# Four of the last eight down pieces, each sent as 88 rows and 40 rows

## The chip, the core and the metric

The kernel runs on one core of a Trainium2 chip. The metric is the device time of one execution in microseconds; a smaller one is better. The engines named below are TensorE (PE; its weight loads are listed as PEld), VectorE (DVE), ScalarE (ACT), GpSimd (POOL) and SyncE (SP), which in this kernel issues nearly all transfers from the chip's memory. The transfers themselves are carried by the core's 16 DMA engines.

## The reference, cut to what matters

Two layers run one after the other over 256 tokens of 1024 features, all in float32. The first is a gated delta rule beside a latent attention, followed by a feed-forward block; the second a state-space branch beside a sliding-window attention, followed by a mixture of 64 experts. The change touches the very end of the mixture:

```python
def expert_block(args):
    xb, e = args
    hid = jax.nn.silu(xb @ w_gate_e[e]) * (xb @ w_up_e[e])
    return hid @ w_down_e[e]
...
return jnp.zeros_like(h2).at[tok].add(ys * wt[:, None].astype(ys.dtype))
```

`w_down_e[e]` has 256 x 1024 elements, 1 MB. The result of the mixture is added to the residual, and that is the output.

## The kernel before, in words

The experts are handled in 20 rounds (`GROUPS`), four or three experts in a round; the last round has the experts 60 to 63. In a round TensorE multiplies the gathered tokens by the gate matrices and by the up matrices of the round's experts, turns the hidden values (`turn`), multiplies them by the down matrices (`out_of_hidden`, line 1441) into a PSUM bank, ScalarE copies this to `y_slot`, TensorE scatters the rows back to their tokens with a selection matrix (`scatter`, line 1416), and VectorE adds that to `xT` (`scattered`). After the last round SyncE stores `xT` in four parts (line 1605).

A matrix of an expert lies in SBUF as 128 partitions of 2048 floats. SyncE issues its loads in the order of use, one transfer to a matrix, and each load waits until TensorE has read what was in its place. The down matrices of the last round are cut by columns into quarters of 512 floats: quarters 0 and 1 come as one transfer of 512 KB to an expert (line 1595), quarters 2 and 3 as one transfer of 256 KB to an expert and quarter (line 1600). So the last eight loads are the pieces of quarter 2 for the experts 60, 61, 62, 63 and then those of quarter 3, each with 128 rows of 2 KB. They wait for nothing.

Each transfer adds 16 to a semaphore when it has landed. The four pieces of quarter 2 share `last_down_landed2` and those of quarter 3 `last_down_landed3`; TensorE waits for 16 x 4 on the first before it multiplies quarter 2 (line 1481) and on the second before quarter 3 (line 1485). In between it scatters the first half. Behind the eight loads SyncE has only the four stores, each of which waits for VectorE.

The instructions of each engine are in a fixed order written out by hand; nothing is planned at run time. In the trace the places of the experts 60, 61, 62 and 63 have the names `con_sb`, `scratch`, `ring` and `ring`.

Of the kernel before, what the change touches and what calls it, by code (L numbers as in the profile page):

```python
# [25 lines left out]
P = 128  # L26
# [32 lines left out]
OWN_IN = [GROUP] + [OWN] * len(OVER_ROUNDS) + [GROUP] * 3  # L59
GROUPS = len(OWN_IN)  # L60
# [52 lines left out]
def own_experts(r):  # L113
    return range(FIRST_OF[r], FIRST_OF[r + 1])
# [10 lines left out]
UNIT_OF = {(name, e): n for n, (name, r, e) in enumerate(EXPERT_UNITS)}  # L125


def build(nc, A, out):
    ctx = ExitStack()
    with ctx:  # L130
        sems = {}

        def S(name):

            if name not in sems:
                sems[name] = ctx.enter_context(nc.semaphore(name))
            return sems[name]
# [204 lines left out]
        def turn_in_places(u):  # L342

            return u - len(GUESTS) if u > GUESTS[-1] else u

        def place_of(u):

            return over_slots[1 - GUESTS.index(u)] if u in GUESTS else expert_slots[turn_in_places(u) % SLOTS]
# [102 lines left out]
        def _(pe):  # L451
# [953 lines left out]
            def scatter(r, n):  # L1405
                if n == 0:
                    pe.wait_ge(S("selw_ready"), r + 1)
                if r == GROUPS - 1 and n >= 2:
                    pe.wait_ge(bank_free("down", r, n), used("down", r, n))
                elif n % 2 == 0:  # L1410
                    pe.wait_ge(bank_free("down", r, n // 2), used("down", r, n // 2))
                b = new("scatter", r, n)
                pe.wait_ge(bank_free("scatter", r, n), used("scatter", r, n) - 1)
                for j in range(2):
                    d = n * 2 + j
                    m = mm(b[:, j * SEQ:(j + 1) * SEQ], y_slot[:, d * P:(d + 1) * P], selw[:, :],  # L1416
                           start=True, stop=True)
                m.then_inc(product_ready, 1)
# [12 lines left out]
            def out_of_hidden(r, n):  # L1431
                if n == 0:
                    pe.wait_ge(bank_free("turn", r), used("turn", r))
                b = new("down", r, n)
                pe.wait_ge(bank_free("down", r, n), used("down", r, n) - 1)
                quarters = slice(n, n + 1) if r == GROUPS - 1 and n >= 2 else slice(2 * n, 2 * n + 2)
                wide_ = (quarters.stop - quarters.start) * 256
                for f in range(2):
                    for j in range(GROUP):
                        w = expert_weights("w_down_e", r, j).rearrange("p (q f m) -> p q f m", q=4, f=2)  # L1440
                        m = mm(b[j * CAP:(j + 1) * CAP, 0:wide_], hidT[:, f, j * CAP:(j + 1) * CAP],  # L1441
                               w[:, quarters, f, :], start=(f == 0), stop=(f == 1),
                               tile_position=(0, j * CAP))
                m.then_inc(product_ready, 1)
# [33 lines left out]
            for e in own_experts(GROUPS - 1):  # L1478
                pe.wait_ge(*place_landed(UNIT_OF["w_down_e", e]))
            out_of_hidden(GROUPS - 1, 0)  # L1480
            pe.wait_ge(S("last_down_landed2"), 16 * OWN_IN[GROUPS - 1])
            out_of_hidden(GROUPS - 1, 2)
            scatter(GROUPS - 1, 0)
            scatter(GROUPS - 1, 1)
            pe.wait_ge(S("last_down_landed3"), 16 * OWN_IN[GROUPS - 1])
            out_of_hidden(GROUPS - 1, 3)
            scatter(GROUPS - 1, 2)
            scatter(GROUPS - 1, 3)
# [5 lines left out]
        def _(sp):  # L1494
# [18 lines left out]
            def early_experts(first, last):  # L1513

                for u in range(first, last):
                    if u == 2:
                        sp.wait_ge(product_ready, made("gates2", 0, "one"))
                        sp.wait_ge(S("yz"), TT * SSD_GROUPS)
                    if u == 6:
                        sp.wait_ge(S("gates2_joined"), 8)  # L1520
                    name_, _, e_ = EXPERT_UNITS[u]
                    sp.dma_start(place_of(u), A[name_][e_]).then_inc(place_landed(u)[0], 16)
# [42 lines left out]
            def columns(a, first, n):  # L1565
                return a[:, 512 * first:512 * (first + n)]
# [30 lines left out]
                    sp.dma_start(place_of(u), A[name][e]).then_inc(place_landed(u)[0], 16)  # L1597
            for q in (2, 3):
                for e in own_experts(GROUPS - 1):
                    sp.dma_start(columns(place_of(UNIT_OF["w_down_e", e]), q, 1), columns(A["w_down_e"][e], q, 1))\  # L1600
                        .then_inc(S(f"last_down_landed{q}"), 16)
            for n in range(4):
                part = slice(2 * n, 2 * n + 2)
                sp.wait_ge(bank_free("scatter", GROUPS - 1, n), used("scatter", GROUPS - 1, n))
# [1740 lines left out]
```

## Time and profile before

| | us |
|---|---|
| median of three runs | 1431.27 (1430.47 to 1432.03) |
| the profiled execution | 1430.8 |
| its span, first to last instruction | 1429.1 |
| TensorE busy | 1366.8 (96%) |
| VectorE busy | 733.1 (51%) |
| GpSimd busy | 401.1 (28%) |
| ScalarE busy | 324.8 (23%) |

The span is the time from the first to the last recorded instruction; the execution is 1.7 us longer. Busy shares are averages over the whole span. The change lies in the last 30 us of it, and for that stretch the views by time say more than the page: the chain of waits, the timeline, and the busy time in short windows.

### The profile page before, as it was taken

The page shows a single profiled execution, that of the slowest core. Times are in us where ns is not written, and L with a number is a line of the kernel's source. Part 1 is how long each engine was busy: PE and PEld are TensorE (multiplying, and loading weights), DVE is VectorE, ACT ScalarE, POOL GpSimd, SP SyncE. Part 2 cuts the span into 40 slices and gives each one's busy share as a digit, 9 for nine tenths or more (in the row PEclk, how much of TensorE's full clock was granted, in tenths as well). Part 3 has the DMA queues.
Part 4 walks back from the last instruction along what each step waited for, and adds up shares of the span by engine and source line. Part 5 has one row for each costly group of instructions (what it writes and reads, how often), then busy time and mean ns, then how long its engine had stood idle before and what let it go on. Part 6 is the DMA issues. An engine that isn't in the chain of part 4 may idle for free.

```text
span 1429.1 us, 27551 instructions
## 1 busy us (share of the span) xinstructions
PE 1366.8 (96%) x11366; PEld 1158.3 (81%) x11366; DVE 733.1 (51%) x1665; ACT 324.8 (23%) x732; POOL 401.1 (28%) x318
## 2 busy tenths in 40 slices
PE   9999999999999999999999999999999998888877
PEld 8978999998899999998888999998666655565544
DVE  3838675341588895668844664544332322222212
ACT  1153311330111111212555540102111111111110
POOL 1516651530388888330001334820000000000000
PEclk9999999999999999999999999999999999999999
DMA  8443534234444445444433445667999999999997
GB/s 343 154 169 133 189 96 163 90 109 156 148 170 159 146 150 216 140 174 147 177 118 139 157 148 194 264 247 292 426 424 425 424 426 425 426 424 427 424 427 314
DMA packets 60843, 349.39 MB, mean 244 GB/s; under 512 B 12872, under 2 KB 13992, under 8 KB 22192
## 3 DMA queue, kind: packets, MB, share of 16 engines
q1 hardware_dynamic: 57408, 339.13, 60.8%
q10 hardware_dynamic: 2960, 6.40, 1.3%
q8 instruction: 91, 1.49, 0.4%
q0 software_dynamic: 352, 2.11, 0.4%
q14 instruction: 32, 0.26, 0.0%
HBM read 396.43 MB, written 1.51 MB: 278 GB/s over the span
## 4 chain that ended last, share of the span: by engine, by line
PE 83%; DMA 7%; DVE 4%; issue 2%; ACT 1%; SPq 1%; POOL 1%; ACTq 0%; DVEq 0%; POOLq 0%
PE bank L584 20%; PE bank L505 15%; PE bank L1393 8%; PE bank L1044 4%; PE bank L519 4%; PE bank L1441 4%; PE bank L1427 4%; PE bank L1416 4%; PE bank L1242 3%; DMA ring<-w_down_e_dram 3%; DMA spare<-w_up_e_dram 2%; DMA work<-w_down_e_dram 2%; PE bank L632 2%; PE bank L771 1%; PE bank L727 1%
## 5 line engine op out<-in xcount | busy, mean ns | idle before, releaser
L2284 DVE TENSOR_TENSOR xT<-xT,bank 128x512 f32<-128x512 f32 (+2 forms) x102 | 64.7, 640 | 228.6 <-PE bank L1416 184.0
L505 PE MATMUL bank<-work,ring 128*128 128x256 f32 x704 | 153.6, 379 | 0.0
L505 PEld LDWEIGHTS bank<-work,ring 128*128 128x128 f32 x704 | 133.4, 190 | 18.8 <-issue 1.0
L1393 PE MATMUL bank<-work 128*32 128x256 f32 x1008 | 128.1, 389 | 19.2 <-issue 14.9
L584 PE MATMUL bank<-hT,ring 128*128 128x128 f32 x832 | 103.4, 276 | 1.3 <-DVE work L2275 1.2
L1393 PEld LDWEIGHTS bank<-work 128*32 128x32 f32 x1008 | 64.2, 112 | 48.7 <-issue 31.2
L584 PEld LDWEIGHTS bank<-hT,ring 128*128 128x128 f32 x832 | 98.0, 192 | 6.5 <-issue 4.4
L1393 PE MATMUL bank<-ring,work 128*32 128x256 f32 x560 | 81.7, 422 | 10.8 <-issue 7.1
L505 PE MATMUL bank<-hT,ring 128*128 128x256 f32 x384 | 85.0, 380 | 1.3 <-DVE work L2275 1.3
L1416 PEld LDWEIGHTS bank<-selw,work 128*128 128x128 f32 x320 | 57.5, 189 | 30.8 <-issue 24.6
L505 PEld LDWEIGHTS bank<-hT,ring 128*128 128x128 f32 x384 | 72.1, 190 | 11.4 <-issue 2.0
L1416 PE MATMUL bank<-selw,work 128*128 128x256 f32 x320 | 79.8, 392 | 0.0
L1427 PEld LDWEIGHTS bank<-work 128*128 128x128 f32 x608 | 70.8, 192 | 7.8 <-issue 7.8
L1427 PE MATMUL bank<-work 128*128 128x128 f32 x608 | 76.0, 278 | 0.0
L1621 POOL TENSOR_TENSOR sq<-ring 128x512 f32<-128x512 f32 x8 | 11.1, 1382 | 228.2 <-DMA ring<-w_gates_dram 139.7
L1621 POOL TENSOR_TENSOR spare<-ring 128x512 f32<-128x512 f32 x25 | 32.6, 1302 | 148.5 <-PE bank L584 65.0
L1624 POOL TENSOR_TENSOR ring<-ring 128x512 f32<-128x512 f32 x53 | 73.2, 1381 | 0.0
L2284 DVE TENSOR_TENSOR con_sb<-con_sb,bank 128x128 f32<-128x128 f32 x111 | 31.9, 287 | 77.1 <-PE bank L584 61.3
L2244 ACT ACTIVATE work<-bank 128x256 f32<-128x256 f32 x76 | 29.2, 384 | 168.9 <-PE bank L1427 168.9
L2275 DVE SCALAR_TENSOR_TENSOR work<-bank,col_sb,work 128x255 f32<-128x255 f32 (+1 forms) x144 | 62.7, 477 | 2.5
L1393 PE MATMUL bank<-hT,work 128*32 128x256 f32 x256 | 62.7, 402 | 0.0
L1393 PEld LDWEIGHTS bank<-ring,work 128*32 128x32 f32 x560 | 39.1, 121 | 27.8 <-issue 16.1
(478 smaller groups left out, 3068.5 us busy)
## 6 DMA issues: line engine op xcount, KB each, us to landing
work<-w_up_e_dram SPq DMA_DIRECT2D x34, 1024.0 KB, 26.1
work<-w_down_e_dram SPq DMA_DIRECT2D x31, 1024.0 KB, 26.2
work<-w_gate_e_dram SPq DMA_DIRECT2D x25, 1024.0 KB, 26.6
ring<-w_up_dram SPq DMA_DIRECT2D x22, 1024.0 KB, 4.8
ring<-w_gate_e_dram SPq DMA_DIRECT2D x22, 1024.0 KB, 26.3
ring<-w_gates_dram SPq DMA_DIRECT2D x20, 1024.0 KB, 4.9
ring<-w_down_e_dram SPq DMA_DIRECT2D x19, 1024.0 KB, 26.3
ring<-w_up_e_dram SPq DMA_DIRECT2D x13, 1024.0 KB, 26.4
```

The source lines that it names most:

```text
L505: m = mm(b[:, j * SEQ:(j + 1) * SEQ], w[:, k, j * P:(j + 1) * P], tile(k), start=(k == 0), stop=(k == kt - 1))
L519: m = mm(b[:, t * 256:(t + 1) * 256], src[:, k, t * P:(t + 1) * P], w[:, k, :], start=(k == 0), stop=(k == KD - 1))
L584: m = mm(bank_[:, place * P:(place + 1) * P], still[:, k, :], moving[:, k, :], start=(k == 0), stop=(k == KH - 1))
L1044: m = mm(bs[n][:, place * P:(place + 1) * P], w[:, k, :], x[:, k, :], start=(k == 0), stop=(k == KB - 1))
L1393: m = mm(b[j * CAP:(j + 1) * CAP, 0:HIDDEN], xg[:, k, j * CAP:(j + 1) * CAP], w[:, k, :], start=(k == 0), stop=(k == KD - 1), tile_positio ...
L1416: m = mm(b[:, j * SEQ:(j + 1) * SEQ], y_slot[:, d * P:(d + 1) * P], selw[:, :], start=True, stop=True)
L1427: m = mm(b[:, j * P:(j + 1) * P], h2_tok[:, t, (n * 2 + j) * P:(n * 2 + j + 1) * P], sel[:, t, :], start=(t == 0), stop=(t == TT - 1))
L1441: m = mm(b[j * CAP:(j + 1) * CAP, 0:wide_], hidT[:, f, j * CAP:(j + 1) * CAP], w[:, quarters, f, :], start=(f == 0), stop=(f == 1), tile_p ...
L1621: nc.gpsimd.tensor_tensor(s[0], w["A21"], w["A22"], ALU.add).then_inc(S(name + "_summed"), 1)
L1624: nc.gpsimd.tensor_tensor(w["A21"], w["A11"], w["A21"], ALU.subtract).then_inc(S(name + "_summed"), 1)
L2275: return v.scalar_tensor_tensor(out=dst, in0=a, scalar=scalar, in1=b, op0=op0, op1=op1)
L2284: return v.tensor_tensor(dst, a, b, ALU.add)
```

## The change

The pieces of the experts with an even number, 60 and 62, are issued as two transfers, of the rows 0 to 87 and of the rows 88 to 127; the pieces of 61 and 63 stay whole. Quarter 2 and quarter 3 have six transfers each in place of four, and TensorE waits for 16 x 6. Nothing else differs.

```diff
-            pe.wait_ge(S("last_down_landed2"), 16 * OWN_IN[GROUPS - 1])
+            pe.wait_ge(S("last_down_landed2"), 16 * 6)
             out_of_hidden(GROUPS - 1, 2)
             scatter(GROUPS - 1, 0)
             scatter(GROUPS - 1, 1)
-            pe.wait_ge(S("last_down_landed3"), 16 * OWN_IN[GROUPS - 1])
+            pe.wait_ge(S("last_down_landed3"), 16 * 6)
             out_of_hidden(GROUPS - 1, 3)
...
             for q in (2, 3):
                 for e in own_experts(GROUPS - 1):
-                    sp.dma_start(columns(place_of(UNIT_OF["w_down_e", e]), q, 1), columns(A["w_down_e"][e], q, 1))\
-                        .then_inc(S(f"last_down_landed{q}"), 16)
+                    to_, from_ = columns(place_of(UNIT_OF["w_down_e", e]), q, 1), columns(A["w_down_e"][e], q, 1)
+                    for rows in (slice(0, 88), slice(88, P)) if e % 2 == 0 else (slice(0, P),):
+                        sp.dma_start(to_[rows, :], from_[rows, :]).then_inc(S(f"last_down_landed{q}"), 16)
```

## Rows read from the trace of the kernel before

**Rows 1.** Page, busy tenths in 40 slices of the span, TensorE and DMA engines.

```profile
PE   9999999999999999999999999999999998888877
...
DMA  8443534234444445444433445667999999999997
```

**Rows 2.** Chain of waits, 1416 to 1430: start us, us, what.

```profile
1410.64 11.77 DMA ring<-w_down_e_dram
...
1422.45 1.07 PE bank L1441 x16
1423.52 1.94 PE bank L1416 x8
...
1425.48 0.69 DVE xT L2284
```

**Rows 3.** Timeline, TensorE: start, us, operation, in brackets the idle time before.

```profile
1416.31 0.59 PE L1441 MATMUL bank<-con_sb,work 128*32 128x512 f32 x1 [2.37 <-DMA ring<-w_down_e_dram]
...
1418.59 0.40 PE L1441 MATMUL bank<-con_sb,work 128*32 128x256 f32 x1 [0.36 <-DMA ring<-w_down_e_dram]
...
1419.60 1.99 PE L1416 MATMUL bank<-selw,work 128*128 128x256 f32 x8
...
1422.45 0.40 PE L1441 MATMUL bank<-con_sb,work 128*32 128x256 f32 x1 [0.86 <-DMA ring<-w_down_e_dram]
```

**Rows 4.** Windows: length, busy time by engine, PEclk, DMA share, GB/s.

```profile
1410.00:1412.00 2.00, 1.92 (x29) 1.52 (x31) 0.00 (x0) 0.00 (x0) 0.00 (x0) 1.00 1.03 410
1412.00:1414.00 2.00, 1.41 (x22) 0.58 (x14) 0.97 (x3) 0.02 (x1) 0.00 (x0) 1.00 1.04 412
1414.00:1416.00 2.00, 0.00 (x0) 0.00 (x0) 0.73 (x3) 0.37 (x1) 0.00 (x0) 1.00 0.76 300
1416.00:1418.00 2.00, 1.69 (x16) 0.49 (x16) 0.00 (x0) 0.00 (x0) 0.00 (x0) 1.00 0.57 221
1418.00:1420.00 2.00, 1.64 (x22) 0.80 (x19) 0.00 (x0) 0.86 (x2) 0.00 (x0) 1.00 0.55 207
1420.00:1420.50 0.50, 0.50 (x4) 0.45 (x3) 0.00 (x0) 0.12 (x1) 0.00 (x0) 1.00 0.41 156
1420.50:1421.00 0.50, 0.50 (x5) 0.42 (x4) 0.17 (x1) 0.00 (x0) 0.00 (x0) 1.00 0.14 37
1421.00:1421.50 0.50, 0.50 (x3) 0.19 (x1) 0.50 (x1) 0.00 (x0) 0.00 (x0) 1.00 0.05 8
```

**Rows 5.** DMA view, 1419 to 1422, in 40 slices; queues: packets, MB, share.

```profile
GB/s 218 218 219 219 191 219 191 191 191 382 191 191 164 164 191 191 164 164 137 109 82 82 55 0 0 27 0 27 0 0 27 0 0 27 27 27 27 27 0 0
...
q8 instruction: 1, 0.02, 2.0%
```

**Rows 6.** Page and DMA view of the whole span: instruction queue, router load.

```profile
q8 instruction: 91, 1.49, 0.4%
...
work<-w_rt_dram SPq DMA_DIRECT2D x1, 288.0 KB, 2.9
```

**Rows 7.** Timeline of SyncE's issues of line 1600, then that line's groups.

```profile
1401.75 0.44 SPq L1600 DMA_DIRECT2D con_sb<-w_down_e_dram  x1
1402.24 2.89 SPq L1600 DMA_DIRECT2D scratch<-w_down_e_dram  x1
1405.17 2.15 SPq L1600 DMA_DIRECT2D ring<-w_down_e_dram  x2
1407.36 1.05 SPq L1600 DMA_DIRECT2D con_sb<-w_down_e_dram  x1
...
1409.55 2.15 SPq L1600 DMA_DIRECT2D ring<-w_down_e_dram  x2
...
L1600 SPq DMA_DIRECT2D ring<-w_down_e_dram x4: 1047/1052/1060, 1405.2 to 1410.6; - x4
```

**Rows 8.** Waits of SyncE, 1400 to 1430: us in total, times, longest.

```profile
SPq L1605 <- DVE xT L2284: 13.4, 4, 9.8
```

## The prediction

> **What bounds the kernel now.** I read the page's slices first [rows 1]. From slice 29 on the DMA engines are busy nine tenths and more, and from slice 34 on TensorE, full until then, falls to eight and seven tenths: the last part streams expert weights, and TensorE waits for them. Then the chain of waits over the last 14 us [rows 2]: the last of the eight down pieces, issued at 1410.64, lands 11.77 us later, at 1422.41. Behind it stand 1.07 us of matmuls, 1.94 us of scatter and VectorE's 0.69 us, and then the store, which this view leaves out: 6.6 us from the landing to the end at 1429.1, none of it touched by the change. So only one time matters, that of the last landing, and before it the landing of the third quarter.
>
> The timeline gives the two waits on which the diff works [rows 3]: TensorE was idle 0.36 us before the matmuls of 1418.59 (quarter 2) and 0.86 us before those of 1422.45 (quarter 3). The third figure there, 2.37 us before 1416.31, is the wait for the pieces of the first half, which were issued earlier and which the change leaves as they are. Between the two waits TensorE works: four groups of quarter 2, then two scatters from 1419.60.
>
> What the last landing waits for is in the windows [rows 4]. Until 1414 the DMA share is 1.03 to 1.04, all sixteen engines. It is 0.57 in 1416 to 1418 and 0.55 in 1418 to 1420, that is 16 x 0.57 = 9 engines at most, though every piece goes to all partitions. So about half of the engines, the early ones, are through by 1416, and the others, the late ones, still have some 4 us of rows queued. From 1420.5 to 1421 the share is 0.14, two engines; after 1421.0 it is 0.05, one engine alone. The DMA view of 1419 to 1422 names a reason for the straggler [rows 5]: one packet of the instruction queue, 2.0% of 16 engines over 3 us, so 0.96 us on one engine; afterwards single 2 KB packets (27 GB/s in a slice) trickle to the end. The whole program has 91 such instruction packets [rows 6]. That the straggler is the engine with this packet is my reading; the view does not number the engines.
>
> **The change part by part.** Experts 60 and 62 have their quarter 2 and quarter 3 pieces sent as 88 and 40 rows. That is four more transfers, the same 2 MB, the same rows of 2 KB; and the two waits of TensorE count to 96 in place of 64, a constant, at no cost.
>
> *Issue.* SyncE issues the eight pieces between 1401.75 and 1411.70, mostly 1.05 us each and 0.04 us between them [rows 7]; the median over the line's main group is 1.052 us. Four more cost 4 x 1.09 = 4.4 us, so the last issue ends at 1416.1 and not at 1411.7. What hides it: a small transfer that is not queued behind others, the router's 288 KB, lands 2.9 us after issue [rows 6], so the last piece could be there at 1416.1 + 2.9 = 1419.0, 3.4 us before the landing of today. Behind these issues only the four stores stand on SyncE, and before the first of them it waited 9.8 us for VectorE [rows 8]; 4.4 us fit in that. So the issues cost nothing. No row shows the issue of a transfer of 88 or 40 rows: the nearest ones bound it at 0.44 us below and 2.89 us above (the first two issues of the line [rows 7]); I take 1.05, the duration of most of them, and keep 2.89 for a rival.
>
> *Where the rows go.* This is the unknown. A piece of 128 rows is 8 rows for each of sixteen engines; 88 and 40 are not multiples of sixteen. Shared out unevenly or by bytes over all sixteen, an engine's load stays within a row or two. Shared out in equal whole shares on fewer engines (88 = 11 x 8, 40 = 10 x 4), some engines carry twelve rows of a split piece, some none. What a row costs a late engine: in 1416 to 1418, 221 GB/s over 9.1 engines is 24.2 GB/s, so 2048 bytes take 85 ns. Four rows more on four pieces are 16 rows, 16 x 0.085 = 1.36 us later; eight rows fewer on four pieces are 32 rows, 2.7 us earlier.
>
> The gain has a ceiling: if both landings come early enough, TensorE becomes the bound and only its idle time goes, 0.36 + 0.86 = 1.22 us. The loss on this account is bounded by the 1.36 us. Between -1.22 and +1.36 I take zero. For the last landing to come earlier, every late engine has to be relieved, and there are about eight of those; the straggler too has to be. If the straggler keeps its eight rows, the landing stays at 1422.4. If it is relieved but another late engine carries twelve rows, that one, through at about 1421.0 today, is through at 1421.0 + 1.36 = 1422.4: the same time. Quarter 2 goes the same way at half the size (0.68 us), and its delay is covered, since the matmuls of quarter 2 and two scatters, 3.0 us from 1418.59 to 1421.6, leave 0.86 us before the last landing.
>
> Sum: the profiled execution took 1430.8 us, its span 1429.1 plus 1.7 around it; issue 0, last landing 0, so 1430.8. The median of the runs shown is 1431.27, 0.5 above that; carried over, 1431.3 us.
>
> **Rivals.**
> *Late engines carry more, the straggler among them.* 88 rows on eleven engines and 40 on ten would put twelve rows of a split piece on ten of the sixteen engines and none on five. If the engine of the instruction packet is one of the ten, the landing is at 1422.4 + 1.36: 1432.7 us. This is the slower side; it decides from the first row that the straggler carries beyond its eight. For it: 88 and 40 divide by no sixteen. Against: it depends on which engine the packet meets, and no view of the profile numbers them. The Trainium skill (DMA: Bandwidth & Descriptors, section "Why a DMA increments its semaphore by 16 and not by 1") says that a transfer runs on the largest number of engines up to sixteen that divides its row count, the lowest-numbered ones, which makes eleven and ten here. By that rule the time is 1431.3 or 1432.7, by where the straggler sits; no run so far shows it.
>
> *The late engines are relieved.* If the late half is just the part that is left out, both waits vanish: 1431.27 - 1.22 = 1430.0 us. For it: the imbalance is plainly there [rows 4]. Against: about eight late engines, and 88 + 40 in equal shares leaves five free at most; a late one that carries more undoes it.
>
> *Issue becomes the bound.* If an uneven transfer takes the 2.89 us of the slowest issue in place of 1.05, four more cost 4 x 2.93 = 11.7 us: the last issue ends at 1423.4, it lands 2.9 us later at 1426.3, and the end moves by 3.9 us to 1435.2. It decides once an added issue takes more than 1.05 + 3.4 / 4 = 1.9 us. Against: 2.89 stands once, directly behind a 0.44, and looks like a full queue.
>
> *The split does nothing*, since rows are dealt over all sixteen engines anyway: 1431.3, not to be told from the forecast by time, only by the windows.
>
> **How the numbers follow.** No change, by either road: 0.56 (1431.3). Late engines carry more: 0.24 (1432.7). Relieved: 0.12 (1430.0). Issue: 0.08 (1435.2). About 0.2%, 2.9 us, is what a measurement of this kernel can tell from no change. The first three cases all lie inside that, so "same" gets 0.89; slower 0.08, the issue case; faster 0.03, for something I did not see, as TensorE's idle time gives at most 1.22 us. The runs of before spread from 1430.5 to 1432.0, some 0.8 to each side; with this the first three cases reach from about 1429.6 to 1433.5, and the range leaves out the issue case and the tails.
>
> **What would show it.** Twelve issues at L1600's successor, ending near 1416: right on the issue; an issue of over 1.9 us: wrong. The DMA share after 1416: if it stays near 0.55 and one engine works alone at the end, the rows did not move or moved to no use; if it is higher between 1414 and 1418 and falls to nothing before 1421, the late engines were relieved. TensorE's idle time before the matmuls of quarter 3: 0.9 us for the forecast, 2.2 for the first rival, none for the second. The prediction is wrong if the last landing lies more than 3 us from 1422.4, or if the time changes while this landing does not.

## The result: 3.4 us slower, and the time is lost before the split pieces are needed

The median after the change is 1435.24 us (1434.26 to 1437.82, eight runs), against 1431.88 us (1430.47 to 1433.19, eight runs) for the kernel before beside it. The ratio is 1.0028, interval 1.0019 to 1.0037; like all ratios here it is estimated from all the runs, and is not the quotient of the medians (1.0023). The forecast was 1431.3, in a range up to 1433.5. Between the medians the change costs 3.4 us, where the sum had bounded a loss at 1.36.

The profiled execution of after took 1437.8 us, 2.6 over its median. The same kernel was therefore profiled a second time (1435.41 us, called the second profile below), and where the two differ both are given.

The slices of the page of after, TensorE and DMA engines, to be held against [rows 1], and its line of the queue that carries the loads (packets, MB, share):

```profile
PE   9999999999999999999999999999999988888776
...
DMA  8443424234445345444434445667999999999997
...
q1 hardware_dynamic: 57428, 339.13, 60.5%
```

The slices hardly differ from those of before: 3.4 us is a tenth of a slice, and a page cannot show it. The packet count can show something else. It was 57408 before, so 20 packets were added with no byte. Four whole pieces became four of 88 and four of 40 rows. If each engine that takes part in a transfer writes one packet to report its end, eleven and ten engines in place of sixteen make 4 x (11 + 10 - 16) = 20.

The Trainium skill (DMA: Bandwidth & Descriptors, section "Why a DMA increments its semaphore by 16 and not by 1") has a transfer run on the largest number of engines up to sixteen that divides its rows; the 20 packets agree with the eleven and ten which that gives.

SyncE's issues in after (start, us, line, tiles, count), and its wait behind them (us in total, times, longest):

```profile
1403.21 3.33 SPq L1602 DMA_DIRECT2D con_sb<-w_down_e_dram  x2
...
1413.69 3.47 SPq L1602 DMA_DIRECT2D ring<-w_down_e_dram  x3
```

```profile
SPq L1606 <- DVE xT L2285: 14.9, 4, 10.4
```

Twelve issues end at 1417.16, and behind them SyncE still waits 10.4 us for VectorE, as it waited 9.8 before [rows 8]. The first of them begins at 1403.21, in before at 1401.75 [rows 7]: this execution is 1.46 us late before the change has begun, and times are counted from that issue from here on.

The chain of waits at the end of after (start, us, what), which answers to [rows 2]:

```profile
1416.42 12.97 DMA ring<-w_down_e_dram
...
1429.43 1.07 PE bank L1441 x16
1430.50 1.94 PE bank L1416 x8
...
1432.46 0.69 DVE xT L2285
```

The last landing is at 1429.39, 26.18 us after the first issue; before it was 1422.41 - 1401.75 = 20.66. So it is 5.5 us later, and the 6.6 us behind it are what they were. The second profile, in the same view, and its first issue:

```profile
1402.06 2.85 SPq L1602 DMA_DIRECT2D con_sb<-w_down_e_dram  x2
...
1415.44 11.57 DMA ring<-w_down_e_dram
```

1427.01 - 1402.06 = 24.95, which is 4.3 us later than before. The profiled execution of before lay 1.1 us under the median of its eight runs, so 4.3 plus the 0.3 by which the first issue is later, less 1.1, is 3.5, near the 3.4 of the medians.

TensorE's timeline in after (idle time in brackets), against [rows 3], and then in the second profile:

```profile
1421.30 1.03 PE L1441 MATMUL bank<-con_sb,work 128*32 128x512 f32 x1 [5.09 <-DMA ring<-w_down_e_dram]
...
1429.43 0.40 PE L1441 MATMUL bank<-con_sb,work 128*32 128x256 f32 x1 [1.82 <-DMA ring<-w_down_e_dram]
```

```profile
1420.43 1.03 PE L1441 MATMUL bank<-con_sb,work 128*32 128x512 f32 x1 [5.46 <-DMA ring<-w_down_e_dram]
...
1427.06 0.40 PE L1441 MATMUL bank<-con_sb,work 128*32 128x256 f32 x1 [0.25 <-DMA ring<-w_down_e_dram]
```

Here is the place of the loss. TensorE starts on the first half 18.09 and 18.37 us after the first issue of the quarters, in before 1416.31 - 1401.75 = 14.56. That is 3.5 and 3.8 us later, of the 5.5 and 4.3 that the last landing loses, though the pieces of the first half are issued ahead of the change and none of them is split. The wait for quarter 2 is gone, and the wait for quarter 3, 0.86 us before, is 1.82 and 0.25. Taken together the two waits change by +0.60 and -0.97 us, which is little beside the 3.5 and 3.8; the rest is TensorE's slower clock, told in the last section.

The windows of after (length, busy time of PE, PEld, DVE, ACT, POOL, granted clock, DMA share, GB/s), against [rows 4]:

```profile
1410.00:1412.00 2.00, 2.00 (x20) 1.88 (x17) 0.00 (x0) 0.00 (x0) 0.00 (x0) 1.00 1.08 388
1412.00:1414.00 2.00, 1.09 (x20) 0.75 (x21) 0.00 (x0) 0.00 (x0) 0.00 (x0) 1.00 0.95 258
1414.00:1416.00 2.00, 1.47 (x26) 0.78 (x18) 0.70 (x2) 0.00 (x0) 0.00 (x0) 1.00 1.03 264
1416.00:1418.00 2.00, 0.21 (x2) 0.00 (x0) 1.00 (x4) 0.38 (x1) 0.00 (x0) 0.94 0.98 239
1418.00:1420.00 2.00, 0.00 (x0) 0.00 (x0) 0.00 (x0) 0.00 (x0) 0.00 (x0) 0.50 0.97 240
```

The last two columns are to be read together. Before, a share of 1.04 went with 412 GB/s, and below that the rate fell with the share (0.57 with 221). After, the share stays between 0.95 and 1.03 from 1412 to 1420, and the rate is 239 to 264. All sixteen engines are busy and move three fifths of what they moved: each packet takes longer. The second profile has the same from 1410 on, 280, 261, 259 and 259 GB/s at shares of 0.98 to 1.03.

### The profile page after: what moved, and what is told of

It is laid out like the page before. It is cut to its first block, busy times and chain, and to the rows that moved or that the text cites. A ratio compares the mean times of both kernels' runs of the same rounds, so it can differ in the third digit from the quotient of the medians.

```text
span 1436.0 us, 27555 instructions
## 1 busy us (share of the span) xinstructions
PE 1368.5 (95%) x11366; PEld 1159.9 (81%) x11366; DVE 732.1 (51%) x1665; ACT 324.8 (23%) x732; POOL 402.0 (28%) x318
## 3 DMA queue, kind: packets, MB, share of 16 engines
q1 hardware_dynamic: 57428, 339.13, 60.5%
## 4 chain that ended last, share of the span: by engine, by line
PE 83%; DMA 7%; DVE 4%; issue 2%; SPq 1%; ACT 1%; POOL 1%; ACTq 0%; DVEq 0%; POOLq 0%
PE bank L584 21%; PE bank L505 15%; PE bank L1393 8%; PE bank L1044 5%; PE bank L1441 4%; PE bank L519 4%; PE bank L1427 4%; PE bank L1416 4%; PE bank L1242 3%; DMA ring<-w_down_e_dram 3%; DMA spare<-w_up_e_dram 2%; DMA work<-w_down_e_dram 2%; PE bank L632 2%; PE bank L771 1%; PE bank L727 1%
## 5 line engine op out<-in xcount | busy, mean ns | idle before, releaser
L1393 PE MATMUL bank<-sq,work 128*32 128x256 f32 x256 | 59.9, 388 | 0.0
```

What stands on the lines that cost most here:

```text
L1393: m = mm(b[j * CAP:(j + 1) * CAP, 0:HIDDEN], xg[:, k, j * CAP:(j + 1) * CAP], w[:, k, :], start=(k == 0), stop=(k == KD - 1), tile_positio ...
```

## The experiments

Three theories were held against the runs. **Load**: eleven and ten engines carry more rows, the other engines are fast as ever. **Issue**: twelve transfers in place of eight, whatever their shape, cost the time. **Place**: in parts of fewer than 128 rows an engine writes partitions that in a whole piece are another engine's share; while such parts are in flight, engines meet at the same part of SBUF, and everything slows down, whole pieces too. Each median stands beside that of the kernel before measured with it, each execution is counted from its first issue of a quarter, and before is 14.56 us from there to the first half.

### The same number of transfers, by columns

```diff
-                    for rows in (slice(0, 88), slice(88, P)) if e % 2 == 0 else (slice(0, P),):
+                    for cols in (slice(0, 256), slice(256, 512)) if e % 2 == 0 else (slice(0, 512),):
-                        sp.dma_start(to_[rows, :], from_[rows, :])...
+                        sp.dma_start(to_[:, cols], from_[:, cols])...
```

> The four pieces are split by columns, two transfers of 128 rows x 1 KB each, so there are twelve transfers in the last two quarters as in the changed kernel, but every one has 128 rows. Theory P (place): a part of 88 or 40 rows is dealt so that engines write partitions which in a whole piece belong to other engines, and engines that meet there slow each other. By it this kernel is like the kernel before, 1431.9 us, at most 0.5 above it for twice as many packets, and the DMA share falls in the tail as before (near 0.55 at some 210 GB/s) and does not stay near 1 at 240 to 260 GB/s. Theory L (load): only the rows per engine count; also 1431.9. Theory I (issue): the four added issues cost the time; then 1435.2 as in the changed kernel.

Measured: 1430.95 us against 1431.87, ratio 0.9995 (0.9986 to 1.0004): no difference. First issue, two windows and the start on the first half:

```profile
1403.42 3.37 SPq L1602 DMA_DIRECT2D con_sb<-w_down_e_dram  x2
```

```profile
1412.00:1414.00 2.00, 1.88 (x30) 1.42 (x33) 0.00 (x0) 0.00 (x0) 0.00 (x0) 1.00 1.02 398
1414.00:1416.00 2.00, 1.14 (x18) 0.36 (x6) 1.21 (x3) 0.29 (x1) 0.00 (x0) 1.00 0.92 344
```

```profile
1418.01 0.95 PE L1441 MATMUL bank<-con_sb,work 128*32 128x512 f32 x1 [2.33 <-DMA ring<-w_down_e_dram]
```

Four transfers more, two waits on 16 x 6, and the first half is there after 14.59 us, 0.03 from before, with a wait of 2.33 us for 2.37. The issue theory falls. The page counts 57984 packets, 576 more than before, which is 4 x (128 + 16): each of the 128 rows of four pieces is two packets in place of one, and each added transfer has sixteen reports. With rows of 1 KB in place of 2 the first window has a full share at 398 GB/s, and in the second the rate falls with the share.

### Halves of 64 rows: equal load

```diff
-                    for rows in (slice(0, 88), slice(88, P)) if e % 2 == 0 else (slice(0, P),):
+                    for rows in (slice(0, 64), slice(64, P)) if e % 2 == 0 else (slice(0, P),):
```

> The four pieces are split into rows 0 to 63 and 64 to 127. Both parts divide by sixteen, so each engine has 4 + 4 rows as in a whole piece. Theory P: each part covers half of the partitions with all engines, so packets stretch as in the changed kernel (DMA share near 1 at under 300 GB/s in the tail) and the time is 2 to 5 us above the kernel before, 1434 to 1437. Theory L: the load of each engine is as before, so 1431.9. Theory I: 1435.2.

Measured: 1434.35 us against 1431.87, ratio 1.0019 (1.0010 to 1.0028). First issue, windows, start on the first half, and the queue's line of the page:

```profile
1403.48 2.30 SPq L1602 DMA_DIRECT2D con_sb<-w_down_e_dram  x2
```

```profile
1412.00:1414.00 2.00, 1.44 (x23) 1.10 (x25) 0.00 (x0) 0.00 (x0) 0.00 (x0) 1.00 1.02 300
1414.00:1416.00 2.00, 1.46 (x26) 0.71 (x17) 0.77 (x3) 0.00 (x0) 0.00 (x0) 1.00 1.06 292
1416.00:1418.00 2.00, 0.14 (x2) 0.00 (x0) 0.93 (x4) 0.38 (x1) 0.00 (x0) 0.89 1.01 281
```

```profile
1421.07 1.03 PE L1441 MATMUL bank<-con_sb,work 128*32 128x512 f32 x1 [4.93 <-DMA ring<-w_down_e_dram]
```

```profile
q1 hardware_dynamic: 57472, 339.13, 60.7%
```

64 packets more than before are four transfers on sixteen engines each: no engine has more rows than another. Still 2.5 us are lost; the share is full at 281 to 300 GB/s, and the first half comes after 17.59 us, 3.0 later. So load alone does not explain it: a part of the change's loss comes with the division into rows as such.

### The same 88 and 40 rows, but not into SBUF

The pieces of quarters 2 and 3 of the experts 60 and 62 are written to a buffer in the chip's memory, once as 88 and 40 rows, once whole. They are missing from the result of both kernels.

```diff
+        beside = nc.dram_tensor("beside", (2, 2, P, 512), F32, kind="Internal").ap()
...
+                    if e % 2 == 0:
+                        to_ = beside[q - 2, e % 4 // 2]
```

> The four split pieces are read as 88 and 40 rows as in the changed kernel but are written to a buffer in the chip's memory, so these experts multiply with what stood in their places before (quarters 2 and 3 of the experts 60 and 62 are left out of the result). Theory P: no engine leaves its partitions in SBUF, so the packets of the whole pieces keep 0.16 us (4 KB) and the GB/s do not sink with a full DMA share; the time is that of e4_beside_whole plus at most 1.4 us for the uneven load. Theory L: plus 1.4 us. Theory I: plus 3.4 us. A fourth, M (the slow part is reading uneven parts from memory): plus 3.4 us and the stretch as in the changed kernel.

> The control of e3_beside_88_40: the same four pieces go to the buffer in memory in one transfer of 128 rows each (the same part of the result is left out). All theories: near the kernel before, 1431.9 us, give or take 1 us for writing 1 MB to memory in place of SBUF.

Measured: 1432.71 us with the parts, ratio 1.0004 (0.9995 to 1.0013), and 1431.14 us whole, ratio 0.9998 (0.9989 to 1.0007), both against 1431.87. The page of the first counts 57428 packets and that of the second 57408, so the parts have gone on eleven and ten engines here too. Windows of the kernel with the parts, then of the one with whole pieces:

```profile
1410.00:1412.00 2.00, 1.90 (x31) 1.38 (x33) 0.00 (x0) 0.00 (x0) 0.00 (x0) 1.00 0.99 394
1412.00:1414.00 2.00, 1.06 (x14) 0.34 (x6) 1.28 (x4) 0.36 (x1) 0.00 (x0) 1.00 1.02 385
```

```profile
1410.00:1412.00 2.00, 2.00 (x26) 1.71 (x29) 0.00 (x0) 0.00 (x0) 0.00 (x0) 1.00 1.03 412
1412.00:1414.00 2.00, 1.46 (x29) 0.63 (x21) 0.52 (x2) 0.00 (x0) 0.00 (x0) 1.00 1.03 409
```

With the same parts on the same numbers of engines, the rate at a full share is 394 and 385 GB/s, where the second profile of the changed kernel has 280 and 261 in the same windows. What slows the packets in after is therefore on the side of SBUF, neither in reading uneven parts from memory nor in the dealing out of rows.

What is left is the load. First issues of the two kernels, with the parts and whole, and the DMA view of each from 1420 to 1424, in slices of 0.1 us:

```profile
1401.41 3.41 SPq L1605 DMA_DIRECT2D beside<-w_down_e_dram  x2
```

```profile
GB/s 82 82 82 61 61 102 61 82 61 102 61 82 61 82 41 41 41 41 20 20 20 21 41 20 20 20 41 0 0 0 0 0 0 0 0 0 0 0 0 0
```

```profile
1401.89 0.61 SPq L1605 DMA_DIRECT2D beside<-w_down_e_dram  x1
```

```profile
GB/s 205 184 205 184 164 102 123 62 61 20 20 20 41 20 20 20 41 20 20 0 0 0 0 0 0 0 0 0 0 0 0 0 0 0 0 0 0 0 0 0
```

The parts leave 82 GB/s at 1420, some three or four engines at the 24.2 GB/s of one, where the whole pieces still have eight (205). Some engines are relieved, as the prediction's second rival had it, but the few that are left carry on to 1422.7, 21.29 us after the first issue; the whole pieces end at 1421.9, after 20.01. So the load makes the last landing 1.28 us later.

The time does not follow from that landing. In the chain of waits of the two kernels, with the parts and whole, TensorE's work runs on from the first half to the end, with no wait for quarter 2 or 3:

```profile
1417.14 5.35 PE bank L1442 x32
```

```profile
1417.62 4.18 PE bank L1442 x32
```

The first half starts 15.73 us after the first issue in both, so beside the same writes to memory the parts delay it by nothing. The 1.17 us by which the two lines differ come from TensorE's granted clock, 0.50 against 1.00 in 1416 to 1418 and 0.50 against 0.71 in 1418 to 1420. Between the medians lie 1.57 us and the two intervals overlap, so this pair gives no price in time for the load.

### A second division with even loads, and half the change

96 and 32 rows, six and two for each of sixteen engines (57472 packets again); and the split of 88 and 40 in quarter 3 alone, where the wait for quarter 2 is on 16 x 4:

```diff
-                    for rows in (slice(0, 88), slice(88, P)) if e % 2 == 0 else (slice(0, P),):
+                    for rows in (slice(0, 96), slice(96, P)) if e % 2 == 0 else (slice(0, P),):
```

```diff
-                    for rows in (slice(0, 88), slice(88, P)) if e % 2 == 0 else (slice(0, P),):
+                    for rows in (slice(0, 88), slice(88, P)) if e % 2 == 0 and q == 3 else (slice(0, P),):
```

> The four pieces are split into rows 0 to 95 and 96 to 127; both divide by sixteen, 6 + 2 rows on each engine, the load of a whole piece. Theory P: the engines again write outside the partitions that they have in a whole piece, so 1433.5 to 1435, like the 64 and 64 rows (1434.35). Theory L: 1431.9.

> Only the two pieces of quarter 3 are split into 88 and 40 rows; quarter 2 comes in whole pieces. Theory P (place plus load, in proportion to the split pieces): about half of the changed kernel's loss, 1.7 us, so 1433.6; the wait for the first half of the down matrices is nearly as before (2.4 us), since fewer 4 KB packets are still under way when the split rows start. Theory L (load alone): 8 rows more on a late engine, 0.7 us, 1432.6. A rival, that only the very last pieces count: the whole loss, 1435.2.

Measured: 96 and 32 rows 1434.19 us against 1432.80, ratio 1.0006 (0.9997 to 1.0015), which by time is not told from no change; quarter 3 alone 1434.43 us, ratio 1.0011 (1.0002 to 1.0020). One window of each:

```profile
1412.00:1414.00 2.00, 1.47 (x29) 0.75 (x21) 0.57 (x2) 0.00 (x0) 0.00 (x0) 1.00 1.05 302
```

```profile
1412.00:1414.00 2.00, 0.75 (x10) 0.20 (x2) 1.60 (x5) 0.38 (x1) 0.00 (x0) 1.00 0.98 268
```

Both have a full share at a low rate, 302 and 268 GB/s. First issue of a quarter and start on the first half, for 96 and 32 rows and then for quarter 3 alone:

```profile
1401.78 2.29 SPq L1602 DMA_DIRECT2D con_sb<-w_down_e_dram  x2
...
1419.78 1.03 PE L1441 MATMUL bank<-con_sb,work 128*32 128x512 f32 x1 [5.44 <-DMA ring<-w_down_e_dram]
```

```profile
1401.11 0.43 SPq L1602 DMA_DIRECT2D con_sb<-w_down_e_dram  x1
...
1417.25 1.03 PE L1441 MATMUL bank<-con_sb,work 128*32 128x512 f32 x1 [3.97 <-DMA ring<-w_down_e_dram]
```

With 96 and 32 rows the first half comes after 18.00 us, 3.4 later than before, though no engine has more rows; the time does not settle it, the trace of this one execution shows it. Half the change costs 1.6 us between the medians, about half of the 3.4. Its first half comes after 16.14 us, 1.6 later, with a wait of 3.97 us; the expectation that this wait would stay near 2.4 was missed. So parts that are issued behind the whole of quarter 2 slow the first half as well, which is still on its way.

### The whole stream of down matrices

To measure the suspected cost by itself, the down matrices of the experts of rounds 3 to 18, 50 transfers of 1 MB, were each divided into two, by rows in one kernel and by columns in the other; the last round stayed as before, and the waits count both parts.

```diff
+                elif in_two(u):
+                    for part in ((slice(0, 64), slice(None)), (slice(64, P), slice(None))):
+                        sp.dma_start(place_of(u)[part], A[name][e][part]).then_inc(place_landed(u)[0], 16)
```

By columns, the parts are `(slice(None), slice(0, 1024))` and `(slice(None), slice(1024, 2048))`.

> The last eight pieces are as in the kernel before. Instead every down matrix of the rounds 3 to 18, 50 transfers of 1 MB in the stretch where the DMA engines are always busy, is sent as rows 0 to 63 and rows 64 to 127, to measure the price of meeting engines by itself. Theory P: while these are under way the engines move some 290 GB/s in place of 425 (as with 64 and 64 rows in the tail), 50 x 1.05 MB x (1/290 - 1/425) = 57 us longer; between 20 and 100 us. Theory L and theory I: within 5 us of e7_stream_columns, since each engine carries the same rows and SyncE's issues wait for room in the queue anyway.

> The control of e6_stream_64_64: the same 50 down matrices are sent in two transfers of 128 rows x 4 KB. Theory P: packets of 4 KB in place of 8 KB, 0.159 x 2 against 0.309 us, 9 ns a row, 8 rows an engine, 50 transfers: 3.6 us longer. Theory I, if a transfer costs SyncE or the engines much by itself: 20 us and more.

Measured: by rows 1630.72 us against 1432.80, ratio 1.1404 (1.1370 to 1.1438); by columns 1434.42 us, ratio 1.0015 (1.0005 to 1.0025). The window of 1300 to 1400, by rows and then by columns:

```profile
1300.00:1400.00 100.00, 58.52 (x480) 33.15 (x478) 14.06 (x35) 9.39 (x22) 0.31 (x7) 0.79 1.01 268
```

```profile
1300.00:1400.00 100.00, 77.73 (x786) 50.73 (x785) 21.45 (x51) 13.18 (x31) 0.18 (x4) 0.93 1.02 423
```

Both have a full share; by rows it moves 268 GB/s, by columns 423. The loss of 198 us is far more than was expected. The divided matrices alone, 52 MB at 268 in place of 423 GB/s, give 196 - 124 = 72 us. But the whole gate and up matrices of those rounds share the stream: together 157 MB, and these give 587 - 372 = 215 us, an upper estimate, as not every one of these rounds waits for its loads. The order of the loss fits a whole stream that slows, not a third of it.

### The changed kernel once more

No edit: the changed kernel as it is, for a second profile and a second time.

> The changed kernel once more, for a second profile, since the first one is of an execution 2.6 us above its median. If place and load add up (64 and 64 rows 2.5 us, the uneven rows sent to memory 1.6 us above their control), the ratio to the kernel before is that of 4.1 us, 1.003. In the trace the low GB/s at a full DMA share and the longer wait for the first half of the down matrices (4.9 to 5.1 us in place of 2.4) come again; if they don't, they are not what costs the time.

Measured: 1435.45 us against 1432.45, ratio 1.0024 (1.0013 to 1.0036). The interval holds the 1.003 of the sum of place and load, and just as well 2.5 us alone, which would be 1.0017, so it confirms neither. Its rows stand in the section on the result: the loss is again at the first half, 3.8 of 4.3 us, and the late landing of the profile of after is partly its own.

## Why the prediction was wrong

*The step that failed* is the first half. The prediction set aside the wait of 2.37 us as one for pieces that were issued earlier "and which the change leaves as they are". They were issued earlier, but they were still in flight: the first issue of a quarter is at 1401.75 and TensorE starts on the first half at 1416.31 [rows 3, 7]. For 14.56 us the two lots share sixteen engines and SBUF, and whatever slows the engines slows that wait. It grew to 5.09 and 5.46 us, and with it 3.5 and 3.8 us of the loss were there. "So only one time matters, that of the last landing" fell with it: with 64 and 64 rows 2.5 us are lost, and from 1404 on the down matmuls (line 1441) of that kernel wait for a load only once, at the first half, and not for the last landing (us in total, times, longest):

```profile
PE bank L1441 <- DMA ring<-w_down_e_dram: 4.9, 1, 4.9
```

*The price of a row* failed with it. "85 ns" came from before's windows, where rows lie in whole pieces, and was held fixed while the division changed. The sum counted how many rows an engine has, and not which partitions they lie in. That is why "The loss on this account is bounded by the 1.36 us" was wrong: 64 and 64 rows move no row from one engine to another in number and lose 2.5 us.

*Issue* came out as said: the twelve take 1417.16 - 1403.21 = 13.95 us, the eight of before 1411.70 - 1401.75 = 9.95 [rows 7], so four more take 4.0, for 4.4 in the sum. The longest issue takes 2.85 us, over the 1.9 that was to speak against it, but one of before took 2.89. Twelve issues by columns cost nothing in time. That the measured 1435.24 is the number of the rival on issues, 1435.2, is luck: it had the last issue end at 1423.4.

*The dealing of rows* was left open, with zero taken between -1.22 and +1.36. The first rival's mechanism was there: eleven and ten engines by the packet count, and a last landing 1.28 us later where the parts went to memory, beside its 1.36. There the end did not go by that landing, and in the changed kernel a price in time for the load is not shown. That the straggler is the engine with the instruction packet was not tested.

How much of the change's time is load stays open. Even parts have the first half after 17.59 and 18.00 us, the 88 and 40 rows after 18.09 and 18.37; beyond that difference, load can only be in the waits of 1.82 and 0.25 us for the last landing, which even parts do not have. By the medians 64 and 64 rows lose 2.5 us and the changed kernel 3.4 and 3.0 in its two timings, with intervals of 1.3 us and more to each side, so the times do not separate them.

*What was shown and what was argued.* Shown: the division by rows slows all transfers at a full DMA share, the division by columns doesn't, and 88 and 40 rows written elsewhere than to SBUF hardly do. That engines meet at a port of SBUF is argued, as no view of the trace shows ports or which engine writes which partition.

The Trainium skill (SBUF — State Buffer, section "Door 1: The DMA port swizzle (why `[64,N]` ≈ `[32,N]`)") places the partitions 0 to 63 behind eight of sixteen ports. The Trainium skill (DMA: Bandwidth & Descriptors, section "The descriptor swizzle") has each engine write one port in a transfer to 128 partitions. By these two, sixteen engines that share a part of 64 rows write through eight ports; the 281 to 300 GB/s of the 64 and 64 rows are in that direction, but no run here shows the ports. The Trainium skill (DMA: Bandwidth & Descriptors, section "Rules for kernel authors") advises against two transfers to the two halves of the partitions, as they share the same engines and serialize. Measured here, such pairs cost time: 268 GB/s in place of 423, and a time 1.14 times as long where the stream has 50 of them.

## What to carry to other kernels

A load into SBUF that has to be cut is cut along the columns, with all 128 partitions in each part: that cost nothing for four pieces and 1.6 us for 50 matrices, and the cut by rows cost 2.5 and 198 us. Before a wait is set aside as untouched, look whether what it waits for is in flight beside the changed transfers. A full DMA share with a low rate says that packets have become slower, so the two columns are to be read together, and a price for each row taken at one division does not hold at another.

## What had not been expected of the hardware

That engines can be at a share of 1.0 and move 239 to 264 GB/s where 412 went before, and that this takes in whole pieces on their way, is told above.

The granted clock of TensorE, 1.00 (2.4 GHz) in all the windows of before [rows 4], falls to 0.50 (1.2 GHz) in 1418 to 1420 of after; TensorE had been idle from 1416.21. The first matmul of the first half then takes 1.03 us for 0.59. The kernel cut by columns has 0.95 us for that matmul, after a wait of 2.33, and loses no time by the medians, so the clock is not what separates it from the kernels cut by rows.

The clock has a part in the loss all the same. From the start on the first half to the start on quarter 3, TensorE works 4.92 us in before (6.14 less the waits of 0.36 and 0.86) and 6.31 and 6.38 in the two profiles of after (8.13 less 1.82, 6.63 less 0.25). By columns it works 6.33 us with no wait: the slower clock fills the time that before spent waiting for quarters 2 and 3. In the kernels cut by rows that slack is gone too, so that nothing of the late first half is made up: with 64 and 64 rows the first half is 3.0 us later and the end of the span 3.1, counted from the first issue. In the second profile, where TensorE waits only 0.25 us for the last landing, it was nearly the bound itself.
